# Delta rule: rows of factors in contiguous pieces with three buffers, q, k and v loaded one by one, and the update of each level by direction

## The diff under test

The rows of factors are kept in DRAM a second time, ordered by chunk, so that each partition's load reads one contiguous piece of 5 KB and not 20 pieces of 256 bytes; they have three buffers where there were two, and both buffers of matrices now lie in the place of q, k, v. The matrices of a unit are kept after each store of a projection instead of two units after each tile. The loads of q, k and v of a unit become three, each with a semaphore of its own, and k and v are loaded a unit earlier. In the levels of the inverse, the update's matmuls go direction by direction, each after its own transposed copy; the last level is wholly split by direction on TensorE, VectorE and ScalarE. Other waits count the new steps.

```diff
-def load_unit(eng, conv_dram, first, n):
+def load_part(eng, conv_dram, first, n, b):
 
     h, g = divmod(n, GROUPS)
-    src = conv_dram.rearrange("(w p) t -> p w t", p=P)[:, 4 * h:4 * h + 4, g * SEQ:(g + 1) * SEQ]
-    eng.dma_start(first["cqkv"][:, n % 2, :, :], src[:, 0:3, :]).then_inc(first["cqkv_in"][n % 2], 16)
+    src = conv_dram.rearrange("(w p) t -> p w t", p=P)[:, 4 * h + b, g * SEQ:(g + 1) * SEQ]
+    eng.dma_start(first["cqkv"][:, n % 2, b, :], src).then_inc(first["part_in"][b][n % 2], 16)
...
-        bc = [room[:, i * brow_w:(i + 1) * brow_w].rearrange("p (q t c) -> p q t c", q=5, t=TPG) for i in range(2)]
-        mats = [room[:, 2 * brow_w:2 * brow_w + 3 * SEQ], first["cqkv"][:, 1, :, :].rearrange("p b c -> p (b c)")]
+        bc = [room[:, i * brow_w:(i + 1) * brow_w].rearrange("p (q t c) -> p q t c", q=5, t=TPG) for i in range(3)]
+        mats = [first["cqkv"][:, i, :, :].rearrange("p b c -> p (b c)") for i in range(2)]
...
-                        src = bass.AP(rows_dram.tensor, n * NROW * SEQ + c * CHUNK, [[0, CHUNK], [P, 5 * TPG], [1, CHUNK]])
-                        sp.dma_start(bc[n % 2][c * CHUNK:(c + 1) * CHUNK, :, :, :].rearrange("p q t c -> p (q t) c"), src).then_inc(bc_in[n % 2], 16)
+                        src = bass.AP(rowsc_dram.tensor, (2 * n + c) * NROW * TPG * CHUNK, [[0, CHUNK], [1, 5 * TPG * CHUNK]])
+                        sp.dma_start(bc[n % 3][c * CHUNK:(c + 1) * CHUNK, :, :, :].rearrange("p q t c -> p (q t c)"), src).then_inc(bc_in[n % 3], 16)
+
+                def keep_rows():
+                    rows_used = NUNITS * NROW * TPG // 2
+                    by_chunk = rowsc_dram.rearrange("(j n c) r x -> j c n r x", j=2, c=2)
+                    sp.wait_ge(rowsT_sb, 1)
+                    for j in range(2):
+                        for c in range(2):
+                            sp.dma_start(by_chunk[j, c], rowsT[0:rows_used, j, c * CHUNK:(c + 1) * CHUNK]).then_inc(rows_out, 16)
+                    sp.dma_start(rows_dram.rearrange("(j p) c -> p j c", j=2), rowsT[0:rows_used, :, :]).then_inc(rows_out, 16)
+                    sp.wait_ge(rows_out, 16 * 5)
 
                 def keep_matrices(n):
                     sp.wait_ge(near_done, n + 1)
                     sp.wait_ge(far_done, n + 1)
                     sp.dma_start(mats_dram[n], mats[n % 2].rearrange("p q d t c -> p (q d t c)")).then_inc(mats_out[n % 2], 16)
-                    if n + 2 < NUNITS:
-                        load_rows(n + 2)
+                    if n + 3 < NUNITS:
+                        load_rows(n + 3)
...
-                        sp.wait_ge(rowsT_sb, 1)
-                        sp.dma_start(rows_dram.rearrange("(j p) c -> p j c", j=2), rowsT[0:NUNITS * NROW * TPG // 2, :, :]).then_inc(rows_out, 16)
-                        sp.wait_ge(rows_out, 16)
+                        keep_rows()
                         sp.wait_ge(ada_ps, PIECES)
-                        load_rows(0)
-                        load_rows(1)
+                        for n in range(3):
+                            load_rows(n)
                         load_cumulated(sp, rows_dram, first, 0)
                     if tile == MAT_TILE + 6:
-                        sp.wait_ge(mats_out[0], 16 * NUNITS // 2)
+                        for i in range(2):
+                            sp.wait_ge(mats_out[i], 16 * NUNITS // 2)
                         load_decays(sp, mats_dram, first, 0)
+                        for b in (1, 2, 0):
+                            load_part(sp, conv_dram, first, 0, b)
+                        load_part(sp, conv_dram, first, 1, 1)
+                        load_part(sp, conv_dram, first, 1, 2)
...
+                        if MAT_U < u <= MAT_U + NUNITS:
+                            keep_matrices(u - MAT_U - 1)
...
-                            sp.wait_ge(mask_taken, 2)
-                            sp.wait_ge(small_ps, 1)
-                            for i in range(4):
-                                sp.wait_ge(out_kept[i], 32)
-                            load_unit(sp, conv_dram, first, n)
                         load_z(sp, conv_dram, first, n)
-                    if MAT_TILE < tile <= MAT_TILE + NUNITS // 2:
-                        for n in range(2 * (tile - MAT_TILE) - 2, 2 * (tile - MAT_TILE)):
-                            keep_matrices(n)
...
+        def step(n, lv, d=1):
+
+            return n * (LV + 1) + lv + 1 + (d if lv == LV - 1 else 0)
+
+        def turned(n, lv, d=1):
+
+            return 2 * (n * LV + lv) + d + 1
...
+        def own(bank):
+
+            return ps[:, bank, 0:HW].rearrange("p (t c) -> p t c", t=TPG)
...
-                load_unit(sp, conv_dram, first, 1)
+                load_part(sp, conv_dram, first, 1, 0)
                 load_late(0)
                 for n in range(NU):
                     sp.wait_ge(xT_done, n + 1)
                     sp.wait_ge(near_done, n + 1)
                     if n + 1 < NU:
                         load_decays(sp, mats_dram, first, n + 1)
-                    if n >= 1:
-                        sp.wait_ge(qeT_done, 2 * n)
-                        if n < NU:
-                            load_cumulated(sp, rows_dram, first, n)
-                        sp.wait_ge(qk_done, n)
-                        if n < NU:
-                            load_late(n)
-                        if n + 1 < NU:
-                            sp.wait_ge(tokv_ps, n)
-                            load_unit(sp, conv_dram, first, n + 1)
+                    if 1 <= n < NU - 1:
+                        load_part(sp, conv_dram, first, n + 1, 0)
                     if n >= 2:
                         sp.wait_ge(oa_done, n - 1)
                         load_z(sp, conv_dram, first, n)
+                    if n + 2 < NU:
+                        sp.wait_ge(tokv_ps, n + 1)
+                        load_part(sp, conv_dram, first, n + 2, 2)
+                    if n + 1 < NU:
+                        sp.wait_ge(qeT_done, 2 * n + 2)
+                        load_cumulated(sp, rows_dram, first, n + 1)
+                        sp.wait_ge(qk_done, n + 1)
+                        load_late(n + 1)
+                    if n + 2 < NU:
+                        load_part(sp, conv_dram, first, n + 2, 1)
...
                 def upd(n, lv):
-                    pe.wait_ge(y_sb, n * LV + lv + 1)
-                    pe.wait_ge(invT_sb, n * LV + lv + 1)
                     if lv < LV - 1:
-                        for t2 in range(TPG // 2):
-                            for d in range(2):
+                        pe.wait_ge(y_sb, step(n, lv))
+                        for d in range(2):
+                            pe.wait_ge(invT_sb, turned(n, lv, d))
+                            for t2 in range(TPG // 2):
                                 for h in range(2):
                                     for tp in ((0, 1), (1, 0))[h]:
                                         src = HALVES[tp]
@@ -1393,16 +1413,19 @@
                                         lo = d * P + t2 * CHUNK
                                         mm = pe.matmul(ps[HALVES[h], tp, lo:lo + CHUNK], invT[n % 2][src, d, slot, :], xb[src, d, slot, :],
                                                        start=True, stop=True)
+                        mm.then_inc(upd_ps, 1)
                     else:
                         for d in range(2):
+                            pe.wait_ge(y_sb, step(n, lv, d))
+                            pe.wait_ge(invT_sb, turned(n, lv, d))
                             for t in range(TPG):
                                 for half in HALVES:
                                     mm = pe.matmul(ps[half, d, t * CHUNK:(t + 1) * CHUNK], xb[half, d, t, :], invT[n % 2][half, d, t, :],
                                                    start=True, stop=True)
-                    mm.then_inc(upd_ps, 1)
+                            mm.then_inc(upd_ps, 1)
...
                 def inverse_turned(n, lv):
-                    act.wait_ge(invT_ps, n * LV + lv + 1)
-                    if lv == 0 and n >= 2:
-                        act.wait_ge(w_ps, n - 1)
                     if lv < LV - 1:
+                        act.wait_ge(invT_ps, step(n, lv))
+                        if lv == 0 and n >= 2:
+                            act.wait_ge(w_ps, n - 1)
                         for d in range(2):
-                            ins = act.activation(slots(invT[n % 2], d), crossed(4, 5, d), ACT.Copy)
-                        ins.then_inc(invT_sb, 1)
+                            act.activation(slots(invT[n % 2], d), crossed(4, 5, d), ACT.Copy).then_inc(invT_sb, 1)
                     else:
-                        act.activation(invT[n % 2][:, :, :, :], pair(4, 5), ACT.Copy).then_inc(invT_sb, 1)
+                        for d in range(2):
+                            act.wait_ge(invT_ps, step(n, lv, d))
+                            act.activation(invT[n % 2][:, d, :, :], own(4 + d), ACT.Copy).then_inc(invT_sb, 1)
...
```

(56 more changed lines are left out.)

14 lines of the change are left out of this document (5 added, 9 removed).

## What the kernel has to compute

```python
def _mixer(h, w_in, conv_w, a_log, dt_bias, gn_w, rpb, w_oa, w_ob, w_out):
    proj = h @ w_in
    split_points = np.cumsum(IN_WIDTHS)[:-1].tolist()
    qkv_a, z_a, beta_a, alpha_a, q_b, k_b, v_b, gate_a, gate_b = jnp.split(proj, split_points, axis=-1)
    o_a = _deltanet_branch(qkv_a, z_a, beta_a, alpha_a, a_log, dt_bias, conv_w, gn_w)
    o_b = _neighbourhood_attention(q_b, k_b, v_b, rpb)
    merged = jax.nn.sigmoid(gate_a) * (o_a @ w_oa) + jax.nn.sigmoid(gate_b) * (o_b @ w_ob)
    return merged @ w_out
...
def _deltanet_branch(qkv, z, beta_logit, alpha, a_log, dt_bias, conv_w, gn_w):
    Bx, L, _ = qkv.shape
    qkv = jax.nn.silu(_centred_dwconv(qkv, conv_w))
    q, k, v = jnp.split(qkv, [HA * DK_A, 2 * HA * DK_A], axis=-1)
    q = _l2norm(q.reshape(Bx, L, HA, DK_A)) * (DK_A ** -0.5)
    k = _l2norm(k.reshape(Bx, L, HA, DK_A))
    v = v.reshape(Bx, L, HA, DV_A).astype(jnp.float32)
    beta = jax.nn.sigmoid(beta_logit.astype(jnp.float32)).reshape(Bx, L, 2, HA)
    g = -jnp.exp(a_log.astype(jnp.float32)) * jax.nn.softplus(
        alpha.astype(jnp.float32).reshape(Bx, L, 2, HA) + dt_bias.astype(jnp.float32))
    flip = lambda t: jnp.flip(t, axis=1)
    o_f = _gated_delta_chunked(q, k, v, g[:, :, 0], beta[:, :, 0])
    o_b = flip(_gated_delta_chunked(flip(q), flip(k), flip(v), flip(g[:, :, 1]), flip(beta[:, :, 1])))
    o = o_f + o_b
    o = (o * lax.rsqrt(jnp.mean(o * o, axis=-1, keepdims=True) + RMS_EPS) * gn_w.astype(jnp.float32)
         * jax.nn.silu(z.astype(jnp.float32).reshape(Bx, L, HA, DV_A)))
    return o.reshape(Bx, L, A_W).astype(qkv.dtype)
...
def _gated_delta_chunked(q, k, v, g, beta):
    """Chunked gated delta rule, one direction.
    q, k: (B, L, H, DK) (q pre-scaled), v: (B, L, H, DV), g: (B, L, H) log-decay <= 0, beta: (B, L, H).
    State S (B, H, DK, DV): S_t = exp(g_t) (I - b_t k_t k_t^T) S_{t-1} + b_t k_t v_t^T ; o_t = S_t^T q_t.
    """
    Bx, L, H, DK = q.shape
    DV = v.shape[-1]
    n = L // CHUNK

    def chunks(t):
        return t.reshape(Bx, n, CHUNK, H, t.shape[-1]).transpose(1, 0, 3, 2, 4)

    qc, kc, vc = chunks(q), chunks(k), chunks(v)
    gc = jnp.cumsum(g.reshape(Bx, n, CHUNK, H).transpose(1, 0, 3, 2), axis=-1)
    bc = beta.reshape(Bx, n, CHUNK, H).transpose(1, 0, 3, 2)
    incl = jnp.tril(jnp.ones((CHUNK, CHUNK), dtype=bool))
    strict = jnp.tril(jnp.ones((CHUNK, CHUNK), dtype=bool), -1)
    diff = gc[..., :, None] - gc[..., None, :]
    decay = jnp.where(incl, jnp.exp(jnp.where(incl, diff, 0.0)), 0.0)
    kk = jnp.einsum("nbhid,nbhjd->nbhij", kc, kc)
    lower = jnp.where(strict, bc[..., :, None] * kk * decay, 0.0)
    rhs = jnp.concatenate([vc * bc[..., None], kc * (bc * jnp.exp(gc))[..., None]], axis=-1)
    sol = lax.linalg.triangular_solve(lower + jnp.eye(CHUNK, dtype=lower.dtype), rhs,
                                      left_side=True, lower=True, unit_diagonal=True)
    u, w = sol[..., :DV], sol[..., DV:]
    qk = jnp.einsum("nbhid,nbhjd->nbhij", qc, kc) * decay

    def step(S, xs):
        q_i, k_i, u_i, w_i, qk_i, g_i = xs
        v_new = u_i - jnp.einsum("bhck,bhkv->bhcv", w_i, S)
        o = (jnp.einsum("bhck,bhkv->bhcv", q_i * jnp.exp(g_i)[..., None], S)
             + jnp.einsum("bhij,bhjv->bhiv", qk_i, v_new))
        g_last = g_i[..., -1:]
        S = (S * jnp.exp(g_last)[..., None]
             + jnp.einsum("bhck,bhcv->bhkv", k_i * jnp.exp(g_last - g_i)[..., None], v_new))
        return S, o

    S0 = jnp.zeros((Bx, H, DK, DV), jnp.float32)
    _, o = lax.scan(step, S0, (qc, kc, u, w, qk, gc))
    return o.transpose(1, 0, 3, 2, 4).reshape(Bx, L, H, DV)
```

## The kernel as it stood

| | us |
|---|---|
| median of 3 runs | 2280.1 |
| profiled execution | 2273.12 |
| span of its profile | 2271.4 |
| TensorE (PE) busy | 2122.9 (93%) |
| VectorE (DVE) busy | 1549.4 (68%) |
| ScalarE (ACT) busy | 1162.3 (51%) |
| GpSimd (POOL) busy | 407.4 (18%) |
| mean granted TensorE clock | 0.966 |

### One profiled run, no edit

One profiled execution on the slowest core, in us unless ns is written; L12 is line 12 of the kernel. 1 busy time (PEld: TensorE's weight loads), 2 busy tenths in 40 slices (PEclk: granted clock), 3 DMA queues, 4 the chain that ended last, 5 costly groups with the idle time before them and its releaser, 6 DMA issues. The chain is left out here.

```text
span 2271.4 us, 39244 instructions
## 1 busy us (share of the span) xinstructions
PE 2122.9 (93%) x15176; PEld 1727.6 (76%) x15176; DVE 1549.4 (68%) x1736; ACT 1162.3 (51%) x1319; POOL 407.4 (18%) x344
## 2 busy tenths in 40 slices
PE   5999997788979999999869999999999999999997
PEld 2777786676767888778748888888888888888885
DVE  5555433366754444634288889898889898889897
ACT  5233221322323333522156777776777776777775
POOL 5100032223311000004310111110111111111101
PEclk9999998899989999999879999999999999999998
DMA  8545478422214321653389999999999999999997
GB/s 308 167 145 162 133 163 184 127 82 77 87 48 135 103 84 66 228 190 116 117 304 363 388 387 384 385 383 388 390 381 385 381 379 389 389 383 385 382 379 280
DMA packets 296737, 579.64 MB, mean 255 GB/s; under 512 B 36936, under 2 KB 91533, under 8 KB 293549
## 3 DMA queue, kind: packets, MB, share of 16 engines
q1 hardware_dynamic: 287261, 552.29, 68.6%
q0 software_dynamic: 4752, 17.30, 2.9%
q10 hardware_dynamic: 4608, 8.39, 1.0%
HBM read 527.46 MB, written 50.48 MB: 254 GB/s over the span
## 5 line engine op out<-in xcount | busy, mean ns | idle before, releaser
L2764 PE MATMUL ps<-whigh,xeT 128*128 128x512 f32 x2048 | 656.0, 394 | 1.5 <-DVE xeT L2936 1.5
L2944 DVE TENSOR_TENSOR wlow<-hT,whigh 128x2048 fp32r<-128x2048 f32 x192 | 432.1, 2285 | 62.7 <-ACT whigh L2868 62.7
L2764 PEld LDWEIGHTS ps<-whigh,xeT 128*128 128x128 f32 x2048 | 385.4, 188 | 80.6 <-issue 1.9
L2764 PE MATMUL ps<-wlow,xeT 128*128 128x512 f32 x1024 | 399.4, 390 | 0.0
L2868 ACT ACTIVATE whigh<-hT 128x2048 fp32r<-128x2048 f32 x192 | 358.7, 1912 | 10.4 <-PE ps L2764 10.4
L2764 PE MATMUL ps<-whigh,hidT 128*128 128x512 f32 x1024 | 328.1, 391 | 0.0
L2944 DVE TENSOR_TENSOR wlow<-oaT,whigh 128x2048 fp32r<-128x2048 f32 x96 | 216.8, 2287 | 41.6 <-ACT whigh L2868 41.6
L2944 DVE TENSOR_TENSOR wlow<-obT,whigh 128x2048 fp32r<-128x2048 f32 x96 | 218.0, 2285 | 21.2 <-ACT whigh L2868 21.2
L2764 PEld LDWEIGHTS ps<-whigh,hidT 128*128 128x128 f32 x1024 | 192.2, 188 | 40.7
L2764 PEld LDWEIGHTS ps<-wlow,xeT 128*128 128x128 f32 x1024 | 193.0, 188 | 37.9
L635 PE MATMUL ps<-h_high,w_high 128*128 128x512 f32 x448 | 182.3, 407 | 22.2 <-ACT out_t L771 16.6
(11 more groups left out here) (339 smaller groups left out, 3241.1 us busy)
## 6 DMA issues: line engine op xcount, KB each, us to landing
hT<-in_w_down SPq DMA_DIRECT2D x66, 1024.0 KB, 9.8
obT<-in_w_up SPq DMA_DIRECT2D x64, 1024.0 KB, 9.9
hT<-in_w_up SPq DMA_DIRECT2D x64, 1024.0 KB, 7.6
hT<-in_w_gate SPq DMA_DIRECT2D x62, 1024.0 KB, 10.6
oaT<-in_w_down SPq DMA_DIRECT2D x62, 1024.0 KB, 8.1
oaT<-in_w_gate SPq DMA_DIRECT2D x34, 1024.0 KB, 10.0
obT<-in_w_gate SPq DMA_DIRECT2D x32, 1024.0 KB, 8.0
oaT<-in_w_ada SPq DMA_DIRECT2D x20, 1024.0 KB, 8.2
```

What stands on the lines that cost most here:

```text
L2764: mm = pe.matmul(out, lhs[x], rhs[y], start=start and i == 0, stop=stop and i == 2)
L2944: dve.tensor_tensor(wlow[slot][:, :], raw[(FIRST + x) % RAW_SLOTS], whigh[slot][:, :].bitcast(F32), ALU.subtract).then_inc(low_done, 1)
```

## On the chip

The kernel now needs 1.2% less time.

The kernel after takes 2249.63 us (median of 3 runs, 2248.40 to 2249.66), the kernel before in the same round 2280.1 us; the ratio is 0.9878, with a 95% interval of 0.9856 to 0.9899. On another chip, in later rounds, the same two kernels took 2249.98 and 2275.5 us, ratio 0.9887 (0.9872 to 0.9901). So the gain is about 25 to 30 us; the kernel before scatters by 8 us from run to run, the one after by 1.5 us.

A forecast was written before the change was run, and what follows sets the result against it. TensorE was taken as the slowest engine but not always fed, in the front phase; 17 us there plus 3 and 3 us in the delta rule made 23 us, giving 2257 us, range 2247 to 2270.

The forecast's parts named there:

- The loads in small pieces as what stalls TensorE: Front phase: sixteen 320 KB row loads in 256-byte pieces fill the DMA engines; 5 KB pieces and a third buffer land in time.
- How TensorE came to wait: Late front: TensorE waits 16.6 us for ScalarE's eviction, which waits for a SyncE store queued behind the building of decay matrices.
- The sum of the front was 17 us, of a ceiling of 21 us: Front: 16.6 us of waiting plus 4.7 us of low clock, 21 us; 17 counted for no store-loop slack and four added stores.
- The store loop "about fits 5.5 us per projection": Front: the remaining loop, a 768 KB store then 3.5 us of GpSimd, about fits TensorE's 5.5 us per projection.
- The delta rule, 3 + 3 us: Delta rule: updates start a copy (0.38 us) earlier, 3 us; split last level overlaps VectorE with TensorE in 8 units, 3 us.
- The order of the loads of q, k and v: Delta rule: load order matters little, for no DMA ends a wait there; no gain counted.
- The other side, 2288 us: Store loop sets the front's pace, no gain there; added VectorE and ScalarE instructions cost the delta rule 8 us; slower 0.03.

## Afterwards

### Why the prediction was right

The forecast was 2257 us, range 2247 to 2270 us, and faster; measured were 2249.63 us and, in another round, 2249.98 us. The direction and the place (the front) were right; several steps of the way were not, and the 6 us forecast for the delta rule were not seen. That the total came close is in part luck: the front gained about 22 us where 17 were counted, and made up for the delta rule.

- **Main cause.** The gain lies in the front phase: the last projection matmuls start at 399.8 us, not 423.4 us, which is 23.6 us of the 23.7 us by which the span fell. TensorE stood still because a cycle that builds the decay matrices of two units took 21 us, three times over, while TensorE made two units of the projection in 10.9 us. The change shortens these cycles to 16.2, 12.5 and 12.8 us, which four PSUM banks bridge. The largest part is the order of SyncE's work: with only the stores of matrices moved to after each unit, the kernel before went from 2275.5 to 2260.55 us (14.3 us by the ratio, of 25.7 us in all); with only that order undone, the kernel after went to 2261.71 us (13 us back by the ratios). Two units of matrices were stored after each tile before (I wrote "after every second tile"), and the first of the two had to wait for the second's projection.
- **The loads in small pieces as what stalls TensorE.** I named the sixteen loads in pieces of 256 bytes as what fills the DMA engines, and expected contiguous pieces and a third buffer to make them land before they are wanted. That holds but is the smaller part: 256-byte pieces put back cost 9 us (2258.1 us), two buffers instead of three 6 us (2254.23 us, an interval that just touches that of the kernel after). The loads do not land clearly sooner: 7.7 us before, 6.9 and 7.6 us in two profiles after. What the large pieces relieve is the stores beside them: with 256-byte pieces put back VectorE waits 11.3 us, six times, for stores of matrices to land, against 2.9 us once. The three parts put back one by one add up to 28 us, and the whole is 25.7 us: they nearly add.
- **How TensorE came to wait.** I said that the eviction waits for a store issued by SyncE. It does not wait for its output buffer: on ScalarE the eviction stands behind the exponential, which waited 13.2 us every second unit for VectorE, which waited 8 us for rows that SyncE had issued late. The rows were issued 6 us after the matrices before them were ready, behind the stores of two projections.
- **The sum of the front was 17 us, of a ceiling of 21 us.** Mis-sized: the 4 us held back for a store loop without slack and for four small stores were not spent. The projection ended 23.6 us earlier, of which about 1.4 us was there before the changed stretch began (ScalarE's eviction at 324.51 against 325.96 us), so some 22 us came. The 16.6 us of idle time and all of the slower clock went: TensorE ran at a granted clock of 1.00 from 360 to 400 us, where it had been at 0.71 to 0.78 from 370 to 410 us.
- **The store loop "about fits 5.5 us per projection".** It takes 12.5 to 12.8 us for two units, 6.3 us each, so it is slower than TensorE. I had counted GpSimd's 3.5 us behind the landing; what follows it is VectorE and ScalarE, 4.9 us (VectorE starts on a unit at 359.24 us and its matrices are stored at 364.17 us; GpSimd had ended at 362.75 us). With the 7.6 us from the issue of the store of two units back (351.66 us) to VectorE's start, that is 12.5 us. It did no harm because there are only three such cycles and the four PSUM banks bridge them; by this count it would set the pace if there were many more units.
- **The delta rule, 3 + 3 us.** Nothing of the 6 us is seen: from its first matmul to the attention the delta rule took 255.0 us before, and 253.8 and 255.6 us in two profiles of the kernel after. With the split by direction taken out of all levels, and the rest of the change kept, the kernel took 2252.46 us against 2249.98 us in another round; the ratios to before, 0.9899 and 0.9887, differ by 2.7 us with overlapping intervals, so what the split alone is worth stays open. The clock blurs it further: between the delta rule's first matmul and the attention TensorE's granted clock was at 0.50 for 35.2 us before, 35.0 and 40.5 us in the two profiles after, and only 24.9 us in the run without the split. ScalarE's copies cost TensorE 10.4 us before, 3.5 us after and 10.8 us without the split; VectorE waited 11.7, 7.6 and 12.7 us for the last level's update. So the split shortens the waits as was said, but the last three units, at full clock and free of pauses, come every 26.9, 26.6 and 26.0 us before, and every 26.8, 27.2 and 25.8 us or 26.5, 26.5 and 25.8 us in two profiles after. Two reasons can be read from the traces. In the inner levels VectorE's queue is full: in the stretch looked at its mask of a level starts 3.7 us after that of the level before, in both kernels (VectorE's timeline after the change is in the next fence). In the last level TensorE's own order sets the pace: in the unit looked at, its update starts 3.25 us after the level's product in both, since the transposition, a step of the scan and the output of two chunks stand between.

```profile
533.00 0.68 DVE L1630 TENSOR_TENSOR inv<-ps,oaT 128x512 f32<-128x512 f32 x1
533.60 0.75 DVE L1702 TENSOR_TENSOR xb<-ps,levelmask 128x256 f32<-128x256 f32 x2
534.38 0.60 DVE L1680 TENSOR_TENSOR vnew<-vnew,ps 64x128 f32<-64x128 f32 x2
534.90 0.68 DVE L1634 TENSOR_TENSOR xTd<-ps,oaT 128x512 f32<-128x512 f32 x1
535.51 0.73 DVE L1716 TENSOR_TENSOR inv<-inv,ps 128x256 f32<-128x256 f32 x2
536.17 0.59 DVE L1694 SCALAR_TENSOR_TENSOR obT<-obT,tab,ps 128x128 f32<-128x128 f32 x2
536.68 0.68 DVE L1665 TENSOR_TENSOR hT<-ps,ro 128x512 f32<-128x512 f32 x1
537.28 0.74 DVE L1702 TENSOR_TENSOR xb<-ps,levelmask 128x256 f32<-128x256 f32 x2
```

None of these rows shows an idle time of VectorE: an update that TensorE can start earlier only waits in VectorE's queue. That these two reasons are why so little came is read from the traces and was not tested by a run of its own.

- **The order of the loads of q, k and v.** I said it matters little. No run changed it alone; with the levels undone and the new loads in place, 257.1 us passed from the delta rule's first matmul to the attention, against 255.0 us before, in a span that scatters by 2 us, and with 10 us less of the low clock. A gain from it is not seen, and a small loss is not excluded.
- **The other side, 2288 us.** It assumed that the store loop and not the loads sets the front's pace, so that nothing is gained. The first half is half true. After the change VectorE starts on a unit within 0.4 us of the landing of the store of two units back, but also just as its own step before ends (359.32 us, against a landing at about 359.2 us), so the trace does not tell the store loop from VectorE's and ScalarE's own chain. With small pieces, and with matrices kept in pairs, VectorE does wait for stores (11.3 and 14.8 us). Either way the loop is 12.8 us long and not 21.

### What to carry to other kernels

Where an engine waits in bursts, find the cycle that makes its wait (here exponential to exponential) and compare its length with what the engine makes in that time, and look at how many microseconds lie between "ready" and "issued" in a queue that works in program order: six of 21 lay there, and moving one call took them away. Count the slack of the banks as well: a side loop longer than the main one costs nothing as long as it ends before the buffers are used up. And a shorter wait on one engine may gain nothing where the engine that comes next has a full queue; that last point is read from the trace and was not tested.

### What the runs showed of the hardware that was not expected

- Loading a row to 64 partitions in one piece of 5 KB each, and not in 20 of 256 bytes, does not clearly shorten the landing (6.9 and 7.6 us in two profiles, against 7.7 us), but a full slice moves 296 GB/s instead of 211 GB/s, and of 36,936 packets under 512 bytes 17,176 are left. With only the small pieces put back full slices moved 236 to 248 GB/s, and VectorE waited 11.3 us for stores of matrices instead of 2.9 us. The benefit goes to the transfers beside them.
- TensorE pauses 1.8 to 2.9 us inside a group of 32 equal matmuls, without a semaphore between them, once in each of units 2 to 4 of the delta rule, before and in both profiles after. Before:

```profile
546.48 0.29 PE L1346 MATMUL ps<-inv,xTd 64*64 64x64 f32 x7
548.81 0.58 PE L1346 MATMUL ps<-inv,xTd 64*64 64x64 f32 x25 [2.04 <-issue]
```

  The three pauses sum to 7.0 us before, and to 6.8 and 8.0 us in two profiles after. Two of the three before, one of three in the first profile after and all three in the second are followed by 3 us or more at a granted clock of 0.50 (486 to 490 us and 517 to 520 us before), and such units are 28 to 33 us long where later ones are 26 to 27. One transfer of 0.02 MB on the instruction queue falls into the stretch of the pause shown (545 to 549 us), but another falls into 549 to 552 us, where there is none. The cause was not tried, and this scatter is as large as what the split by direction may be worth.
- After the front phase TensorE's clock is granted at 0.50, its lower level of 1.2 GHz. TensorE stands still for 3.2 us (3.5 us after) between its last projection and the delta rule's first product, and for 2.1 us behind that product. Before, the clock fell at about 428.8 us, behind that product, and came back at 442.5 us; after, it fell at about 402.8 us, inside the first gap, and came back at 423.3 us, 6.8 us longer. In the run without the split it was low from 403.1 to 413.4 us and again from 423.6 to 427.0 us. Feeding the front better did not remove this stretch; what sets its length was not tried.
